# Sixty-eight matmuls with an unread result between the products of the routing stage

## What was changed

`keep_warm(n)` issues n float32 matmuls of 128x128 by 128x128, constant operands, into the first bank of `lat`. They wait on nothing and signal nothing. Nobody reads their result; the first expert product starts that bank anew. There are 12 after the first table, 10 after the second ranks, 12 after the second table, 22 after the counts and 12 after the first turn_x.

```diff
+            def keep_warm(n):
+                for _ in range(n):
+                    pe.matmul(lat[:, 0, 0:P], ones[:], ident[:], start=True, stop=True)
+
...
             pe.wait_ge(S["slots_set"], 1)
             table(0, True, False)
+            keep_warm(12)
             pe.wait_ge(S["hot_set"], 2)
             ranks(HALF, True)
+            keep_warm(10)
             pe.wait_ge(S["slots_set"], 2)
             table(HALF, False, True).then_inc(S["tabs_done"], 1)
+            keep_warm(12)
 
             pe.wait_ge(S["gblk_set"], 1)
...
             pe.matmul(main[:, 1, 512:512 + NE], ones[:], tot_all[:], start=True, stop=True).then_inc(S["cnt_done"], 1)
+            keep_warm(22)
...
             b, cs = plain(0)
             turn_x(b, True)
+            keep_warm(12)
             gate_up("g", b, cs[0], True)
```

## The program it belongs to

```python
x = x + g1 * (jnp.concatenate([y_rnn_l, y_conv_l], axis=-1) @ w_out)
m_l = (rmsnorm(x, norm2_g) * (1 + sc2) + sh2).reshape(-1, d)
x = x + g2 * hier_moe(m_l, *moe_args).reshape(x.shape)
return rmsnorm(x, final_norm_g)

def hier_moe(xt, wg, bg, we, be, w_gate, w_up, w_down):
    grp = jnp.argmax(xf @ wg + bg, axis=-1)                  # 1 of 4 groups
    e_logits = (xf @ we + be).reshape(t_n, 4, 8)
    top_p, top_local = lax.top_k(softmax(e_logits[arange(t_n), grp]), 2)
    ...                                                      # blocks of 128 tokens by expert
    def run_block(args):
        xblk, e = args
        return (jax.nn.silu(xblk @ w_gate[e]) * (xblk @ w_up[e])) @ w_down[e]
    ...
```

## The kernel as it stood

| what | us |
|---|---|
| median of 3 runs | 1176.63 (1175.49 to 1179.51) |
| the profiled execution, its own time | 1175.4 |
| its span in the profile | 1173.4 |
| TensorE busy (PE) | 1039.3, 89% of the span |
| VectorE (DVE) | 910.3, 78% |
| ScalarE (ACT) | 668.2, 57% |
| mean granted clock | 0.94 |
| share of the chain that ended last | PE 78%, DVE 12%, ACT 4%, DMA 3% |

### Profiler output for the unedited kernel

One profiled execution on the slowest core, in us unless ns is written; L12 is line 12 of the kernel. 1 busy time (PEld: TensorE's weight loads), 2 busy tenths in 40 slices (PEclk: granted clock), 3 DMA queues, 4 the chain that ended last, 5 costly groups with the idle time before them and its releaser, 6 DMA issues.

```text
span 1173.4 us, 13622 instructions
## 1 busy us (share of the span) xinstructions
PE 1039.3 (89%) x4760; PEld 832.1 (71%) x4760; DVE 910.3 (78%) x858; ACT 668.2 (57%) x603; POOL 288.0 (25%) x223
## 2 busy tenths in 40 slices
PE   5899899789999799959999999999999999999700
PEld 2476676577887588857888888888888888888500
DVE  2774687788979635576988988988889889889568
ACT  5535778650213021325778778778777787787412
POOL 0030142123422000011432233233233222332173
PEclk9899998899999899958999999999999999999955
DMA  9521112123654433189899999999999999998273
GB/s 336 186 72 42 36 37 73 36 71 115 208 180 179 179 127 125 73 324 397 320 389 377 372 387 369 384 385 368 389 380 379 388 367 390 393 378 320 109 306 125
DMA packets 73867, 295.37 MB, mean 252 GB/s; under 512 B 12678, under 2 KB 47590, under 8 KB 61543
## 3 DMA queue, kind: packets, MB, share of 16 engines
q1 hardware_dynamic: 64328, 278.10, 62.7%
q0 software_dynamic: 9504, 16.80, 3.8%
HBM read 283.33 MB, written 29.36 MB: 266 GB/s over the span
## 4 chain that ended last, share of the span: by engine, by line
PE 78%; DVE 12%; ACT 4%; DMA 3%; issue 2%; POOL 1%; SPq 1%; POOLq 0%; DVEq 0%; ACTq 0%
PE main L751 12%; PE main L752 12%; PE main L753 12%; PE lat L751 10%; PE lat L753 10%; PE lat L752 10%; PE main L1000 2%; PE lat L862 2%; DVE fin_x L1995 2%; PE b L1030 1%; DVE fin_y L1984 1%; PE b L907 1%; DVE fin_y L1383 1%; DMA x_all<-in_x 1%; PE b L765 1%
## 5 line engine op out<-in xcount | busy, mean ns | idle before, releaser
L1672 DVE TENSOR_TENSOR w_lo<-raw,w_hi 128x2048 fp32r<-128x2048 f32 x192 | 428.8, 2288 | 56.0 <-ACT w_hi L1252 56.0
L1252 ACT ACTIVATE w_hi<-raw 128x2048 fp32r<-128x2048 f32 x192 | 356.9, 1912 | 11.2 <-PE lat L753 6.7
L751 PE MATMUL lat<-w_hi,xT_hi 128*128 128x512 f32 x512 | 207.3, 405 | 5.3 <-DVE xT_lo L1893 5.3
L753 PE MATMUL lat<-w_hi,xT_lo 128*128 128x512 f32 x512 | 201.3, 393 | 0.0
L752 PE MATMUL lat<-w_lo,xT_hi 128*128 128x512 f32 x512 | 200.9, 392 | 0.0
L751 PE MATMUL main<-h_hi,ws_hi 128*128 128x512 f32 x320 | 129.7, 405 | 4.5 <-POOL ws_lo L617 4.3
L753 PE MATMUL main<-h_hi,ws_lo 128*128 128x512 f32 x320 | 125.8, 393 | 0.0
L752 PE MATMUL main<-h_lo,ws_hi 128*128 128x512 f32 x320 | 125.7, 393 | 0.0
L751 PEld LDWEIGHTS lat<-w_hi,xT_hi 128*128 128x128 f32 x512 | 97.4, 190 | 32.5 <-DVE w_lo L1672 7.7
L753 PEld LDWEIGHTS lat<-w_hi,xT_lo 128*128 128x128 f32 x512 | 96.8, 189 | 21.2
L752 PEld LDWEIGHTS lat<-w_lo,xT_hi 128*128 128x128 f32 x512 | 97.2, 190 | 18.3
(11 more groups left out here) (287 smaller groups left out, 1677.2 us busy)
## 6 DMA issues: line engine op xcount, KB each, us to landing
raw<-in_exp_w_gate SPq DMA_DIRECT2D x32, 2048.0 KB, 10.6
raw<-in_exp_w_up SPq DMA_DIRECT2D x32, 2048.0 KB, 11.8
raw<-in_exp_w_down SPq DMA_DIRECT2D x32, 2048.0 KB, 11.3
piece<-in_ada_w SPq DMA_DIRECT2D x24, 1024.0 KB, 5.4
piece<-in_w_in SPq DMA_DIRECT2D x10, 1024.0 KB, 5.7
fin_y<-y_d SPq DMA_DIRECT2D x8, 1024.0 KB, 12.2
x_all<-in_x SPq DMA_DIRECT2D x2, 2048.0 KB, 9.8
piece<-in_w_out SPq DMA_DIRECT2D x4, 1024.0 KB, 6.0
```

What stands on the lines that cost most here:

```text
L751: pe.matmul(out_ap, a[0], b[0], start=first, stop=False)
L753: return pe.matmul(out_ap, a[1], b[0], start=False, stop=last)
L1252: act.activation(w_hi[k][:], raw[c.slot][:, UNIT * hf:UNIT * hf + UNIT], ACT.Copy).then_inc(S["hi_done"], 1)
L1672: dve.tensor_tensor(w_lo[k][:], raw[c.slot][:, UNIT * hf:UNIT * hf + UNIT], w_hi[k][:], ALU.subtract)\
```

## Forecast, written ahead of the run

It took TensorE to bound the kernel from 527.74 us on, behind short VectorE-fed products at the lower clock. An earlier first expert product and its full speed sum to 3 to 4 us, less about 0.5: 1173.6 us, range 1169.5 to 1180.0.

## On the chip

Change in run time: -0.29%.

The changed kernel took 1174.00 us (median of 17 runs, 1168.86 to 1176.01) against 1177.49 us for the kernel before (17 runs, 1174.54 to 1179.59). The ratio is 0.9971, 95% interval 0.9962 to 0.9981: 3.4 us faster (2.2 to 4.5). The profiled execution took 1172.9 us, with a span of 1170.9 us and a mean granted clock of 0.951 (0.940 before).

The account below looks back on a forecast made before the run.

Parts of the forecast that it names:

- The first twelve fillers: Just after the table: 5.3 us at half speed against a wait of 2.81, ranks about 2 us late, clock raised near 504.
- The token table is ready about 0.8 us earlier: Before the gate table: ranks take 1.2 instead of 2.4 us, the second table 1.8 instead of 3.6; ready 0.8 us earlier.
- The product of the gate table saves 3.5 us: At the 16 matmuls that take 7.04 us: 3.5 us saved, and VectorE's wait of 2.64 us for them goes.
- Of that only 1 to 2 us reaches the first expert product: Gathered tokens end last; turn_x starts at 522 to 523, takes 1 instead of 2 us; first product 1 to 2 us sooner.
- The first product at full speed saves another 1.85 us: At the first expert work, some 3.7 us of which ran at half speed before: full speed saves another 1.85 us.
- Some 0.5 us is lost to overruns behind the first: In the waits filled: about 0.5 us taken off the gain for fillers that overrun a wait.
- All of it reaches the end: Behind the first expert product: everything there is TensorE's own and moves up.
- The other side: Short fillers don't raise the clock: overruns of 2.5, 2, 2, 8 and 2.4 us, part hidden, about 1188 us; slower had 0.20.

## Looking back

### Why the prediction was right

The time was forecast at 1173.6 us, 3.0 us below the 1176.63 us then known, and measured at 1174.0 us, 3.4 us faster than a kernel before that came to 1177.49 us. That the two times lie 0.4 us apart is in part luck, as the steps below show. The gain of 0.29% lies at the border of the two outcomes that were held about equally likely, faster (0.41) and within 0.3% (0.39).

The main cause of the measured 3.4 us is TensorE's clock. The fillers of 128 columns, issued back to back, raise it from 1.2 to 2.4 GHz while the routing stage (the short products between the mixer and the experts) still runs, and it stays there into the first expert block. With fillers of 32 instead of 128 columns, which take the same time each, the granted clock was 0.50 from 500 to 540 us and the kernel was 14 us slower than before, not 3.4 faster.

In the steps, times "counted from the first table" run from the start of the first half of the token table in each trace; turn_x is the transposing of a block's gathered tokens, xT_hi and xT_lo its rounded result and the rest.

- The first twelve fillers start at the lower clock, delay the ranks by about 2 us and raise the clock near 504 us. Right: the delay was 2.25 us, counted from the first table, and the ranks at 504.38 us ran at the full clock. That these twelve are needed is not so. Without them the kernel took 1174.70 us against 1177.26, and the ranks and the ten fillers behind them raised the clock.
- The token table is ready about 0.8 us earlier. A term that was somewhat large, and not what its own parts give: 5.3 us of fillers against a wait of 2.81 is a delay of 2.5 us, less 1.2 and 1.8 for the faster ranks and second half table leaves 0.5. VectorE's read of the table (id_tab, at 510.53 us before and 510.18 after) came 0.54 us earlier, counted from the first table. The parts were 2.25 us of delay, 1.14 saved up to VectorE's read of the ranks and 1.65 up to its read of the token table.
- The product of the gate table saves 3.5 us and VectorE's wait of 2.64 us for it goes. Right, with a slightly smaller term: 3.76 instead of 7.04 us, so 3.3, and no wait.
- Of that only 1 to 2 us reaches the first expert product, since the gathered tokens then end last. Right: VectorE was ready for xT_lo at 523.3 us, 3.3 us sooner than before, counted from the first table, and then waited 1.31 us for xT_hi, behind tokens that came at 522.39 us. The product started 1.95 us sooner, counted from the first table.
- The first product at full speed saves another 1.85 us. Right: to the second turn_x it took 11.02 instead of 12.79 us, 1.77 less. Start and speed make 3.72 us, of the 3.83 us by which the third turn_x came sooner.
- Some 0.5 us is lost to overruns behind the first. Too much: the last twelve fillers ended only about 0.1 us behind xT_lo, and ahead of the second half table, the gate table and the transposes TensorE still waited 0.17, 0.44 and 0.18 us.
- All of it reaches the end. Not shown to the last microsecond: TensorE was busy without a gap from 560 to 1070 us in both kernels, but at the end of the span, counted from the first table, 2.7 of the 3.8 us are left in the two profiled executions. The part behind the third turn_x, the same code in all of them, took 616.2 to 618.3 us in the eight profiled executions, so the lost 1.1 us can't be put down to the change. By the ratio of all runs the gain was 3.4 us.
- The other side, fillers that don't raise the clock, was put at 1188 us, with part of the overruns hidden. With narrow fillers it was 1191.58 us, so that was 3.6 us too low. The steps were 2.20, 1.57, 1.71, 7.34 and 1.87 us at the five places, each a little less than forecast, but they add up: the first product started 14.7 us late and the kernel took 14 us longer. Hardly anything was hidden.

What the prediction did not look at is which fillers earn the gain. The first three groups alone gave a ratio of 0.9971 (0.9961 to 0.9981), which these runs do not separate from all five, and the last two alone gave 1.0003 (0.9994 to 1.0012). But the first three reach their gain in another way. With them alone the first product started 1.26 us sooner, ran 4.9 us at the lower clock, and the second turn_x came 0.72 us sooner than before, against 3.72 us with all five. In both profiled executions the second block then kept the full clock, which it lost in the changed kernel and in the kernel before, and gave 1.7 us. With the last two alone the first product started 3.37 us late, and the full clock in the first and the second block gave 1.8 and 1.7 us back. So what starts the first product sooner is work that raises the clock ahead of the gate table; whether it must come ahead of the second half of the token table was not tried. What keeps the first product at full speed are the 22 fillers ahead of the first turn_x: with them and without the last twelve it ran at the full clock too. Why the same wait of 2.37 us ahead of the second block is followed by a fall in some kernels and not in others stays open; filling it was not tried.

With the wide fillers (128 columns) the granted clock went from 0.50 (500 to 510 us before) to 1.00 (510 to 540 us after). The Trainium skill, "TensorE: Matmul & The Clock Gate", section "What's actually happening", says of the gate that "the default state is throttled, and activity releases the throttle". The traces agree for the wide fillers. With the narrow ones TensorE was just as busy, all 40 us from 500 to 540, and the clock stayed at 0.50.

### What to carry to other kernels

A stage of short, dependent products can run at the lower clock from end to end, and its rates and the granted clock of its windows show it. Filler matmuls can pay there if they raise the clock (here those of 128 columns did and those of 32 did not) and fit into the waits at the clock they will really run at; a wait of 2.8 us holds six fillers of 0.43 us, not twelve. Price each group by leaving it out: here two groups of twelve, each left out by itself, made no measurable difference, and the last two groups alone, issued after the gate table, gained nothing.

### What the runs showed of the hardware

- A float32 matmul with 32 columns took as long as one with 128 at the lower clock: 5.31 and 5.38 us for twelve. As fillers the two are opposites, 14 us slower and 3.4 us faster than the kernel without.
- Narrow products did not lower a full clock at once: the gate table (32 columns) ran 3.76 us throughout at the full clock, with wide fillers on both sides.
- Waits of the same length ended differently. After 2.37 us ahead of the first product, with 22 fillers ahead of the transposes and none behind them, the clock held; after 2.37 us ahead of the second block it fell in the changed kernel and held in the kernels with only the first three or only the last two groups.
